# Sampled attention units one step later in a shared schedule, and the first key transpose inside it

## The edit

The bases of the six sampled units go from 0, 3, 6, 9, 12, 15 to 1, 4, 7, 10, 13, 16. The first unit's key transpose had a place of its own, in the last round of the compression, since step -1 is not in the plan; with base 1 it falls in step 0, and the separate call goes.

```diff
-        BASE = (0, 3, 6, 9, 12, 15)
+        BASE = (1, 4, 7, 10, 13, 16)
         SAMPLE_PARTS = {"keys": -1, "scores0": 0, "scores1": 1, "turn": 2, "values": 3, "output": 4}
...
                     if x == len(us) - 1:
                         ve.wait_ge(sem("mask_ready"), after("mask_ready", l))
                         p_max(0)
-                        sample_part("keys", 0, *sample_units[0])
                         combine(u, 1, before(x))
                         second_layer(u)
```

## What the kernel has to compute

```python
def _nsa_core(q_c, q_r, q_pos, kc, vc, c_end, ks_blk, vs_blk, kw, vw, w_pos, gates):
    s = jnp.einsum('bthgd,bchd->bthgc', q_c, kc) * scale          # compressed keys
    p_cmp = _masked_softmax(s, mc)
    o_cmp = jnp.einsum('bthgc,bchd->bthgd', p_cmp, vc)
    score = _cmp_to_slc(p_cmp.sum(axis=3), n_slc)
    _, idx = lax.top_k(score, k_sel)                               # selected blocks
    ...
    o_slc = ...   # softmax attention over the selected blocks
    o_win = ...   # softmax attention over the window
    return gates[..., 0:1] * o_cmp + gates[..., 1:2] * o_slc + gates[..., 2:3] * o_win
```

## Where the time went without the edit

| what | value |
|---|---|
| median of three runs | 2067.69 us |
| profiled execution's own time | 2064.35 us |
| its span | 2062.3 us |
| TensorE matmul busy | 1957.1 us (95%) |
| VectorE busy | 1116.0 us (54%) |
| ScalarE busy | 483.5 us (23%) |
| GpSimd busy | 578.9 us (28%) |

### One profiled run, no edit

How to read it: one execution, slowest core, us unless ns; L and a number is a source line. 1 busy time by engine, 2 the same in 40 slices (tenths; PEclk the granted TensorE clock), 3 DMA queues, 4 the chain that set the end, 5 groups by cost and what they waited for, 6 DMA issues and landing times. The chain is left out here.

```text
span 2062.3 us, 32227 instructions
## 1 busy us (share of the span) xinstructions
PE 1957.1 (95%) x12314; PEld 1610.5 (78%) x12314; DVE 1116.0 (54%) x2225; ACT 483.5 (23%) x1106; POOL 578.9 (28%) x722
## 2 busy tenths in 40 slices
PE   7999998888999999999999999798899999999997
PEld 5789985656888888888887899655588888888885
DVE  4466766762456356354446767588525454554524
ACT  3341123332211111012224211233322111111121
POOL 2001313443213233433300122144421322333322
PEclk9999997999999999999999999799999999999998
DMA  8504542421322222224521064433312322222211
GB/s 273 121 1 144 176 144 113 165 93 42 94 82 82 82 82 82 82 82 112 165 70 41 12 216 143 164 119 129 93 46 69 91 82 82 82 82 82 82 31 49
DMA packets 246647, 205.33 MB, mean 100 GB/s; under 512 B 26808, under 2 KB 232352, under 8 KB 244064
## 3 DMA queue, kind: packets, MB, share of 16 engines
q1 hardware_dynamic: 231680, 126.13, 21.2%
q0 software_dynamic: 14816, 77.15, 10.3%
HBM read 197.09 MB, written 14.48 MB: 103 GB/s over the span
## 5 line engine op out<-in xcount | busy, mean ns | idle before, releaser
L921 PE MATMUL ps<-ar,w 128*128 128x272 f32 x960 | 226.6, 393 | 0.0
L410 PE MATMUL ps<-hT,wr 128*128 128x272 f32 x896 | 212.7, 395 | 0.6 <-ACT ov L1539 0.6
L921 PEld LDWEIGHTS ps<-ar,w 128*128 128x128 f32 x960 | 182.6, 190 | 37.4
L410 PEld LDWEIGHTS ps<-hT,wr 128*128 128x128 f32 x896 | 171.4, 192 | 36.6 <-issue 1.4
L1709 ACT ACTIVATE ar<-ps 128x272 f32<-128x272 f32 x168 | 66.7, 397 | 541.3 <-PE ps L921 366.8
L410 PE MATMUL ps<-hT,ar 128*128 128x272 f32 x640 | 151.6, 393 | 0.8 <-ACT ov L1539 0.6
L410 PEld LDWEIGHTS ps<-hT,ar 128*128 128x128 f32 x640 | 121.4, 190 | 27.0 <-issue 2.4
L1324 POOL TENSOR_TENSOR ar<-ar 128x272 f32<-128x272 f32 x56 | 48.8, 872 | 308.4 <-ACT ar L1709 308.4
L1264 POOL TENSOR_SCALAR ov<-ov,sm 128x128 f32<-128x128 f32 (+3 forms) x92 | 94.8, 1043 | 126.5 <-DVE sm L2154 126.5
L410 PE MATMUL ps<-ov,wr 128*128 128x272 f32 x480 | 115.1, 393 | 0.0
L1819 DVE RECIPROCAL ps<-ps 128x272 f32<-128x272 f32 x16 | 29.9, 1866 | 142.1 <-ACT ps L1442 142.1
(11 more groups left out here) (397 smaller groups left out, 3818.1 us busy)
## 6 DMA issues: line engine op xcount, KB each, us to landing
wr<-in_ffn_w_in SPq DMA_DIRECT2D x53, 512.0 KB, 3.8
ar<-in_ffn_w_in SPq DMA_DIRECT2D x43, 512.0 KB, 3.9
wr<-in_ffn_w_down SPq DMA_DIRECT2D x27, 512.0 KB, 3.7
ar<-in_ffn_w_down SPq DMA_DIRECT2D x21, 512.0 KB, 3.8
ar<-in_cache_win_kv POOLq DMA_DIRECT2D x4, 2048.0 KB, 8.2
out_s_win<-in_cache_win_kv SPq DMA_DIRECT2D x16, 508.0 KB, 7.9
wr<-in_w_in SPq DMA_DIRECT2D x14, 512.0 KB, 3.4
ar<-in_w_in SPq DMA_DIRECT2D x12, 512.0 KB, 3.5
```

What stands on the lines that cost most here:

```text
L410: mm = lambda o, a, b, st, sp: nc.tensor.matmul(o, a, b, start=st, stop=sp)
L921: j = nc.tensor.matmul(pst[:, b + i, 0:TH], w[:, k, :], rhs(k), start=first and k == 0, stop=k == 3, skip_group_check=True)
```

## Expected

No engine was taken as full; waits in the engines' common order bound the attention. Per layer at most 1.27 + 1.96 + 2.05 - 0.91 = 4.4 us, 8.7 for both, halved to 4.3: 2072 us, between 2063 and 2080.

## On the chip

Run time went up by 2.2%.

The changed kernel took 2111.18 us (median of four runs, 2104.97 to 2123.84), against 2069.02 us for the kernel before on the same chip: 42 us more by the medians. The estimated ratio is 1.022, with a 95% interval from 1.0192 to 1.0247. The prediction was 2072 us.

What follows compares the result with a forecast made beforehand.

Steps and rivals of the forecast that it cites:

- displaced work: Front of each layer's attention: up to 1.96 us of sampled score work leaves a TensorE wait and goes elsewhere.
- The meeting of the second unit: Middle of the attention: its turn moves to step 6, onto the tile's score shift; the wait grows about 2.05 us.
- The fifth unit: Middle of the attention: meets the tile's weighing instead of its score shift, about as long, so nothing is given back.
- The front: Start of each layer's attention: transpose in step 0 delays row maxima up to 1.27 us; up to 1.96 us work displaced.
- The end: End of each layer's plan: a step without sampled work gets some and a 0.91 us wait is filled, a gain.
- The halving: Sum over both layers: part of the displaced 1.96 us fills other waits, so 4.3 us was taken of 8.7 us.

## Review

### Why the prediction was right in direction and wrong in size

**What the loss is.** The change cost 42 us because sampled pieces came to stand in steps where TensorE had to wait for VectorE or ScalarE, and because its clock then stood at the lower level for longer. In the first layer's attention the same matmuls were busy 161.1 in place of 147.9 us, and TensorE was idle 35.6 in place of 25.7 us. About half of the loss went away with two edits. Moving the turns of prompt tiles 1 and 3 one step later took 14 us off (2097.0 in place of 2111.2 us), nearly all of it at step 4, where the tile's turn had followed the double key transpose of a sampled unit (4.66 us of VectorE). With the first unit's key transpose also back in the compression, 21 us were gone (2090.1 us). That transpose put back alone returned 7.7 us (2103.5 us), which is not clear of the scatter.

The other half, 10.8 and 12.6 us in the two attention stages, is for the most part (8.7 and 10.0 us) longer matmul time at an equal count. Some 6 us a layer of it lie between prompt units 14 and 17. There the second score piece of the fifth sampled unit, now in step 14, waits 1.51 us for ScalarE and then takes 6.92 in place of 3.53 us, at a granted clock of 0.50 in place of 1.00. With the last two sampled units put back, that stretch took 28.2 us, as before the change (28.4), in place of 34.6 us.

**The step that failed first: matmul time was taken as fixed.** The prediction added waits and displaced work, and gave no term to the clock. In the changed kernel the matmuls of the first layer's attention ran at a granted clock of 0.82 in place of 0.89, and 13.1 of the 23.1 us that this stage grew by are the same work at a lower clock. After a wait of 2.72 us, 30 score matmuls took 7.03 us; with the tile's turn one step later that wait was gone, and the same 30 took 3.60 us. The Trainium skill, page "TensorE: Matmul & The Clock Gate", Part 1, says that "the default state is throttled, and activity releases the throttle". The rows agree in direction: the granted clock was 0.50 in the 11.3 us behind that wait, and 1.00 over the same matmuls without it.

**The meeting of the second unit** was predicted to raise its wait from 1.18 to 3.23 us, because its step now holds a tile's score shift and two key transposes. Measured: 3.21 us, and 3.23 us in the second layer. The step was right, but it left out that the values behind it then took 5.07 in place of 3.69 us.

**The fifth unit** was said to keep its wait, since one tile piece takes the place of another. That step failed: the piece in the step behind counts too. There the tile's turn asks for one of the three PSUM banks (buffers for matmul results) that the small pieces share, and finds it held until VectorE has come through its transposes. One wait of 3.23 us became two, 2.96 and 2.12 us. The same meeting at step 4, which the prediction didn't see, gave 2.72 us and the low clock behind it, and cost more.

**The front** was priced at 1.27 us of delay, a transpose of 2.31 us less 1.04 us in which VectorE had been idle, and at most 1.96 us of displaced work a layer. The subtraction failed: VectorE had been idle because TensorE did a sampled score piece first, and the same change took that piece away. With the transpose put back alone the row maxima follow the selection without idle time and come 3.5 us earlier than in the changed kernel. Both terms come to 3.2 us a layer, 6.5 us in all. With the first unit left wholly in its old place and only the other five moved, the kernel took 2093.3 us, 18 us less than the changed one. That is no clean price of the front, since the first unit's values then lie in step 3 and no longer behind the tile's turn of step 4; so the size of the two terms together stays open.

**The end** was to gain 0.91 us a layer. It didn't: a late wait of 0.91 us for GpSimd is still there at the changed kernel's end, and near the end 16 value matmuls took 1.98 in place of 1.09 us.

**The halving** from 8.7 to 4.3 us rested on displaced work that would fill other waits, though only 3.9 of the 8.7 us were displaced work. It went the wrong way. TensorE's idle time grew by 9.9 and 11.8 us a layer: work moved out of one wait made others elsewhere.

**What stays open.** What makes up the rest of the second half, some 5 us a layer ahead of prompt unit 14, what the front costs by itself, and how much the low clock costs apart from the waits that it follows. Extra matmuls put into waits raised the clock at the front and brought 2.8 us in the first layer and 0.7 us in the second by prompt unit 5; further on they stood behind the wait and cost 6.11 us, so this run doesn't answer it.

### What to carry to other kernels

In a schedule that several engines share, ask of a moved piece not only what else lies in its new step, but what the step behind it needs from the same engine and from the same buffers. Where TensorE waits in between, price a longer wait with the matmuls that follow it at the lower clock, from rows of the same form at either level. When two orders are compared at a mark on the way, count what each has done by then: here a score piece of 3.6 us lay on either side of the mark. A control matters: the move that saved 14 us in the changed kernel cost 13 us in the kernel before.

### What the runs showed that I had not expected

Two sampled units two steps apart in place of three cost 15.4 us in the first layer by prompt unit 5: one wait of 7.22 us behind two key transposes, and the low clock after it (32 score matmuls in 7.05 us). And a shift that leaves every engine's work the same (VectorE 1116.0 and 1116.1 us busy) moved the granted clock of a whole stage from 0.89 to 0.82.
